# More places for gathered expert rows, in columns borrowed from other tensors

**Profile.** How to read it: one execution, slowest core, us unless ns; L and a number is a source line. 1 busy time by engine, 2 the same in 40 slices (tenths; PEclk the granted TensorE clock), 3 DMA queues, 4 the chain that set the end, 5 groups by cost and what they waited for, 6 DMA issues and landing times.

```text
span 4628.8 us, 54190 instructions
## 1 busy us (share of the span) xinstructions
PE 3646.6 (79%) x19165; PEld 2770.8 (60%) x19165; DVE 2619.4 (57%) x5586; ACT 2381.7 (51%) x4295; POOL 1405.1 (30%) x1160
## 2 busy tenths in 40 slices
PE   7999799994788998776777778798878666666666
PEld 5666576663676666754555566566666555555555
DVE  3565345125667775634674555498542666756744
ACT  3222211013877454754555576656473566666665
POOL 0000000002233232424444323333331445555554
PEclk9999899997999999887888889999888666666666
DMA  2000222346889999989999988999998999999998
GB/s 78 28 28 28 94 83 87 105 122 249 313 331 381 354 369 345 416 342 364 366 342 381 354 336 294 353 411 386 364 413 287 391 389 418 416 420 419 418 406 334
DMA packets 293641, 1390.11 MB, mean 300 GB/s; under 512 B 35112, under 2 KB 100328, under 8 KB 153094
## 3 DMA queue, kind: packets, MB, share of 16 engines
q0 software_dynamic: 158720, 1143.02, 62.1%
q1 hardware_dynamic: 134669, 243.89, 15.2%
HBM read 1353.22 MB, written 33.95 MB: 300 GB/s over the span
## 4 chain that ended last, share of the span: by engine, by line
PE 39%; DMA 24%; ACT 11%; DVE 10%; issue 3%; POOL 1%; SPq 1%; ACTq 0%; DVEq 0%; POOLq 0%
DMA p_ring<-in_peer_uv,p_idx 17%; PE psum L1947 10%; PE psum L1309 7%; DVE p_ring L2015 4%; PE psum L1388 4%; ACT p_ring L1981 4%; PE psum L1313 3%; DMA t_w<-in_w_query 3%; PE psum L929 3%; PE psum L1354 2%; ACT L1976 1%; DVE group L1541 1%; DMA group<-in_x_all 1%; ACT p_act_w L1978 1%; PE psum L944 1%
## 5 line engine op out<-in xcount | busy, mean ns | idle before, releaser
L1927 POOL DMA_INDIRECT p_ring<-in_peer_uv,p_idx x1088 | 1332.9, 1225 | 2574.9 <-PE psum L1947 1901.9
L1947 PE MATMUL psum<-ident,p_ring 128*128 128x128 f32 x8704 | 1485.7, 329 | 773.5 <-ACT p_ring L1981 773.2
L1947 PEld LDWEIGHTS psum<-ident,p_ring 128*128 128x128 f32 x8704 | 1237.3, 171 | 1054.7 <-ACT p_ring L1981 969.2
L2015 DVE CUSTOM_DVE_ANT_0 p_ring<-p_ring,p_xn 128x1024 f32<-128x1024 f32 x1088 | 1324.5, 1220 | 860.3 <-DMA p_ring<-in_peer_uv,p_idx 859.4
L1981 ACT ACTIVATE p_ring<-p_ring,p_act_w 128x1024 f32<-128x1024 f32 x1088 | 1249.7, 1149 | 35.5
L1976 ACT ACTIVATE p_gl<-p_hid 128x1 f32<-128x1 f32 x1088 | 217.0, 199 | 998.8 <-DVE p_hid L2015 997.2
L1309 PE MATMUL psum<-group,t_w 128*128 128x384 f32 (+1 forms) x1344 | 443.0, 473 | 0.2 <-DMA t_w<-in_w_conv 0.2
L1978 ACT ACTIVATE p_act_w<-p_gl,p_w 128x1 f32<-128x1 f32 x1088 | 320.5, 295 | 35.3
L1388 PE MATMUL psum<-group,t_w 128*128 128x384 f32 (+1 forms) x768 | 280.3, 509 | 61.4 <-DMA t_w<-in_w_query 60.2
L1309 PEld LDWEIGHTS psum<-group,t_w 128*128 128x128 f32 x1344 | 246.9, 192 | 125.9 <-issue 5.3
L1388 PEld LDWEIGHTS psum<-group,t_w 128*128 128x128 f32 x768 | 150.3, 208 | 137.7 <-DMA t_w<-in_w_query 63.6
(11 more groups left out here) (315 smaller groups left out, 4025.0 us busy)
## 6 DMA issues: line engine op xcount, KB each, us to landing
t_w<-in_w_merge SPq DMA_DIRECT2D x72, 768.0 KB, 8.3
t_w<-in_w_query SPq DMA_DIRECT2D x48, 576.0 KB, 7.7
p_ring<-in_peer_uv,p_idx POOLq DMA_INDIRECT x1088, 9.6
group<-in_cache_kT SPq DMA_DIRECT2D x64, 256.0 KB, 7.0
group<-in_cache_v SPq DMA_DIRECT2D x64, 256.0 KB, 3.5
t_w<-in_w_conv SPq DMA_DIRECT2D x24, 512.0 KB, 7.7
t_w<-in_w_outs SPq DMA_DIRECT2D x24, 512.0 KB, 7.8
t_w<-in_w_fox SPq DMA_DIRECT2D x24, 512.0 KB, 21.4
```

The lines of the kernel that those rows point to most:

```text
L1927: pool.indirect_dma_start(ring[:, at % RING, :], None, io["peer_uv"], bass.IndirectOffsetOnAxis(ap=idx[:, u, c:c + 1], axis=0)).then_inc(r ...
L1947: last = pe.matmul(acc[u][:, k * P:(k + 1) * P], ring[:, at % RING, D + k * P:D + (k + 1) * P], ident[:, :], start=(c == 0 and k % 4 == 0) ...
L2015: dve.tensor_tensor_reduce(out=ring[:, g, 0:D], in0=ring[:, g, 0:D], in1=xn[:, u, :], scale=1.0, scalar=0.0, op0=ALU.mult, op1=ALU.add, ac ...
```

**Timings so far.**

| | before |
|---|---|
| median of 3 runs | 4639.39 us (4613.4 to 4644.55) |
| the profiled execution | 4631.82 us, its span 4628.8 us |
| TensorE busy (matmuls) | 3646.6 us, 79% |
| VectorE busy | 2619.4 us, 57% |
| ScalarE busy | 2381.7 us, 51% |
| DMA | 1390.11 MB, mean 300 GB/s |
| first and last issue of a gather | 1093.8 us and 4596.9 us |

**Task.**

```python
# per layer
xn = rmsnorm(x); z = xn @ w_in          # conv, HGRN and attention branches, and merge gates
m  = sum_b sigmoid(gate_b) * (branch_b @ w_branch[b])
h  = x + m @ w_out
y  = h + peer(rmsnorm(h))               # final rmsnorm follows
# peer, for a block of tokens xb
q = (xb @ wq); s = q @ keys             # two halves of 128 keys
top_s, pos = top_k(sums of the top 16 of both halves, 16); w = softmax(top_s)
hid = einsum('td,thkd->thk', xb, u[eidx])
act = gelu(hid) * w
out = einsum('thk,thkd->td', act, v[eidx])
```

**Change tried.** The rows of slots may also stand in columns of three large tensors that hold the trunk's groups (`group0`, `group1`, `group2`), while nothing else needs them: one more place (in `group2`) from slot 0 up to slot 317, one (in `group1`) from slot 311 to 415, and three (in `group0`) from slot 429 on, beside the 6 of the ring. The order of the places is worked out when the program is built. The list of free places is first in, first out, and a gather waits for the transposes of the last slot that stood in its place. Some columns move: two weight buffers of the attention, and the order of the three branches' four-column parts in a group (convolution, HGRN, attention becomes HGRN, convolution, attention). Two steps of the trunk get a wait for the last slot that used a borrowed place.

```diff
-                    last = dve.tensor_tensor(keep["branch"][c][:, bass.ds(i + 4, 1), :], ...
+                    last = dve.tensor_tensor(keep["branch"][c][:, bass.ds(i, 1), :], ...
...
+MORE = ((0, SAMPLE + 8), (PLAN1.end + 8, FOX2.start - 12), (FOX2.start + 2, 2000), (FOX2.start + 2, 2000), (FOX2.start + 2, 2000))
+PLACES = RING + len(MORE)
+def places():
+    free, given, uses, last = list(range(RING)), [], {}, {}
+    for at in range(17 * 64):
+        free = [RING + x for x, (first, _) in enumerate(MORE) if first == at] + free
+        while free[0] >= RING and MORE[free[0] - RING][1] <= at:
+            free.pop(0)
+        x = free.pop(0)
+        uses[x] = uses.get(x, 0) + 1
+        given.append((x, uses[x], last.get(x)))
+        last[x] = at
+        free.append(x)
+    return given, last
...
+        given, last_use = places()
+        row = [ring[:, x, :] for x in range(RING)] + [groups[2][:, 3840:5888], groups[1][:, 0:2 * D]] + [
+            groups[0][:, 2 * D * x:2 * D * (x + 1)] for x in range(3)]
...
-        w_fox, w_af = [groups[1][:, 3072:4096], groups[1][:, 6144:7168], groups[2][:, 2560:3584]], hbuf
+        w_fox, w_af = [groups[1][:, 4608:5632], groups[1][:, 6144:7168], groups[2][:, 3840:4864]], hbuf
...
             if g == 2:
+                eng.wait_ge(row_free, after(last_use[RING + 1] + 1))
                 eng.wait_ge(exp_ok, after(DB))
...
                 dve.wait_ge(pv, after(b + 1))
+                dve.wait_ge(row_free, after(last_use[RING] + 1))
...
-                    if at >= RING:
-                        pool.wait_ge(row_free, after(at - RING + 1))
-                    pool.indirect_dma_start(ring[:, at % RING, :], None, io["peer_uv"],
-                                            bass.IndirectOffsetOnAxis(ap=idx[:, u, c:c + 1], axis=0)).then_inc(row_loaded[at % RING], 16)
+                    g, _, before = given[at]
+                    if before is not None:
+                        pool.wait_ge(row_free, after(before + 1))
+                    elif g == RING:
+                        pool.wait_ge(fo_ok, after(12))
+                        pool.wait_ge(lft_ok, after(2))
+                    elif g == RING + 1:
+                        pool.wait_ge(h_stored, after(16 * 6))
+                        pool.wait_ge(xn_ok, after(6))
+                    elif g > RING + 1:
+                        pool.wait_ge(pv, after(DB))
+                    pool.indirect_dma_start(row[g], None, io["peer_uv"],
+                                            bass.IndirectOffsetOnAxis(ap=idx[:, u, c:c + 1], axis=0)).then_inc(row_loaded[g], 16)
```

More of the change, by code:

```diff
@@ L458, in _ @@
                 for c, (off, n) in enumerate(THIRDS):
-                    last = dve.tensor_tensor(keep["branch"][c][:, bass.ds(i + 4, 1), :], o[:, off:off + n].unsqueeze(1),
+                    last = dve.tensor_tensor(keep["branch"][c][:, bass.ds(i, 1), :], o[:, off:off + n].unsqueeze(1),
                                              gate[:, off:off + n].unsqueeze(1), ALU.mult)
@@ L652, in stage_experts @@
         wsum, iota = m.sb("p_wsum", [P, HEADS, 1]), m.sb("p_iota", [P, TOPK])
-        hid, gl, act_w = m.sb("p_hid", [P, RING]), m.sb("p_gl", [P, RING]), m.sb("p_act_w", [P, RING])
+        hid, gl, act_w = m.sb("p_hid", [P, PLACES]), m.sb("p_gl", [P, PLACES]), m.sb("p_act_w", [P, PLACES])
         stat, stat_f = m.sb("t_stat", [P, 3, 2]), m.sb("p_stat_f", [P, 2])
@@ L718, in stage_experts @@
         fox[0] = fox[0][:7] + (cs[:, 0:GW],)
-        row_loaded = [m.sem(f"p_row_loaded{n}") for n in range(RING)]
+        row_loaded = [m.sem(f"p_row_loaded{n}") for n in range(PLACES)]
         w_loaded = [m.sem(f"t_w_loaded{u}") for u in range(3)]
@@ L1312, in units_pe @@
                         elif unit.kind == "M":
-                            last = pe.matmul(value[:, 0:n], wst[k % 3][:, (c - 8) * P:(c - 7) * P], branch[g][:, 4 * plan.parts[unit.n][1] + c - 8, :],
+                            last = pe.matmul(value[:, 0:n], wst[k % 3][:, (c - 8) * P:(c - 7) * P], branch[g][:, (4, 0, 8)[plan.parts[unit.n][1]] + c - 8, :],
                                              start=(c == 8), stop=(c == 11))
@@ L1335, in units_pe @@
                     for i in range(4):
-                        last = pe.matmul(gate[:, 0:n], mean_w[:, :], (branch[g][:, i, :], squares[g][:, i, 0:n])[unit.n],
+                        last = pe.matmul(gate[:, 0:n], mean_w[:, :], (branch[g][:, 4 + i, :], squares[g][:, i, 0:n])[unit.n],
                                          start=(i == 0), stop=(i == 3))
@@ L1418, in units_act @@
                     act.wait_ge(cen_ok, after(g + 1))
-                    act.activation(squares[g][:, :, 0:n], branch[g][:, 0:4, :], ACT.Square).then_inc(sq_ok, 1)
+                    act.activation(squares[g][:, :, 0:n], branch[g][:, 4:8, :], ACT.Square).then_inc(sq_ok, 1)
                 else:
@@ L1431, in swish_act @@
             for i in range(4):
-                act.activation(branch[g][:, i, :], branch[g][:, i, :], ACT.Silu, scale=ln[:, 0, i:i + 1], bias=ln[:, 1, i:i + 1]).then_inc(sw_ok, 1)
+                act.activation(branch[g][:, 4 + i, :], branch[g][:, 4 + i, :], ACT.Silu, scale=ln[:, 0, i:i + 1], bias=ln[:, 1, i:i + 1]).then_inc(sw_ok, 1)
         def rest_act(act, plan):
@@ L1516, in conv_dve @@
                 gate, value = th[unit.z % 2], banks[g][2 + unit.value]
-                streams = [(ext[g][:, :], acc_p[g][:, 0:full], branch[g][:, i, 0:full], full)]
+                streams = [(ext[g][:, :], acc_p[g][:, 0:full], branch[g][:, 4 + i, 0:full], full)]
                 if g == 2:
@@ L1521, in conv_dve @@
                                          value[:, full:n].rearrange("p (b t) -> p b t", b=DB), ALU.mult))
-                    streams.append((ext_s[i % 2], acc_s, branch[g][:, i, full:n].rearrange("p (b t) -> p b t", b=DB), DT))
+                    streams.append((ext_s[i % 2], acc_s, branch[g][:, 4 + i, full:n].rearrange("p (b t) -> p b t", b=DB), DT))
                 dve.tensor_tensor(ext[g][:, HALO:HALO + full], gate[:, 0:full], value[:, 0:full], ALU.mult).then_inc(glu_ok, 1)
@@ L1542, in conv_dve @@
                                                         part, ALU.mult, ALU.add))
-            y = branch[g][:, 0:4, :]
+            y = branch[g][:, 4:8, :]
             mean, var = plan.of("L")
@@ L1946, in _ @@
                     for k in range(KD):
-                        last = pe.matmul(acc[u][:, k * P:(k + 1) * P], ring[:, at % RING, D + k * P:D + (k + 1) * P], ident[:, :],
+                        last = pe.matmul(acc[u][:, k * P:(k + 1) * P], row[given[at][0]][:, D + k * P:D + (k + 1) * P], ident[:, :],
                                          start=(c == 0 and k % 4 == 0), stop=(c == slots - 1 and k % 4 == 3), is_transpose=True,
@@ L1973, in _ @@
                     at = slots_to(t) + c
-                    g = at % RING
+                    g, use, _ = given[at]
                     act.wait_ge(dot_ok, after(at + 1))
@@ L1979, in _ @@
                     act.wait_ge(act_ok, after(at + 1))
-                    act.wait_ge(row_loaded[g], 16 * (at // RING + 1))
-                    act.activation(ring[:, g, D:2 * D], ring[:, g, D:2 * D], ACT.Copy, scale=act_w[:, g:g + 1]).then_inc(v_ok, 1)
+                    act.wait_ge(row_loaded[g], 16 * use)
+                    act.activation(row[g][:, D:2 * D], row[g][:, D:2 * D], ACT.Copy, scale=act_w[:, g:g + 1]).then_inc(v_ok, 1)
                     for x in work:
@@ L2012, in _ @@
                     at = slots_to(t) + c
-                    g = at % RING
-                    dve.wait_ge(row_loaded[g], 16 * (at // RING + 1))
-                    dve.tensor_tensor_reduce(out=ring[:, g, 0:D], in0=ring[:, g, 0:D], in1=xn[:, u, :], scale=1.0, scalar=0.0,
+                    g, use, _ = given[at]
+                    dve.wait_ge(row_loaded[g], 16 * use)
+                    dve.tensor_tensor_reduce(out=row[g][:, 0:D], in0=row[g][:, 0:D], in1=xn[:, u, :], scale=1.0, scalar=0.0,
                                              op0=ALU.mult, op1=ALU.add, accum_out=hid[:, g:g + 1]).then_inc(dot_ok, 1)
```

**Effect.** The edit hardly moved the run time (-0.47%).

The changed kernel takes 4603.89 us (median of 9 runs, 4590.44 to 4618.14) beside 4623.94 us for the kernel before (9 runs, 4613.4 to 4644.55): a ratio of 0.9953, 95% interval 0.9931 to 0.9974. The gain is real and small, about 20 us where 100 us were forecast. The profiled execution of the changed kernel has a span of 4611.5 us (4628.8 us before).

A forecast was written before the change was run, and what follows sets the result against it. The prediction took the ring's places to bound gather starts, with DMA bandwidth limiting the gain: 4639 us less 100 us beside the trunk, 0 from the tail and new waits, gave 4539 us, stated as 4540, range 4450 to 4620.

The forecast's parts named there:

- the ring decides when a gather starts: From the first gathered row to the end; GpSimd waited 1381.9 us for places between 1300 and 3700 us.
- the second: Between 1300 and 3700 us, more places bridge stalls holding about 150 us of idle DMA time; two thirds taken, 100 us.
- The upper bound of 308 us: Between 1300 and 3700 us: 868.12 MB at the tail's 415 GB/s take 2092 us, 308 us less than 2400.
- the tail is saturated and gives nothing: From 3750 us on, one DMA queue is at 98.7% and 415 GB/s, so extra places give nothing.
- new waits for lent columns cost nothing: New waits for the lent columns lie behind work long done: 0 us.
- The strongest way to the other side: Nine gathers in flight delay some 130 weight loads by 1 us each, rows gain nothing: about 4770 us; slower by over 1%: 0.04.

**Why the gain was 20 us and not 100.**

The prediction said that the ring decides when a gather starts, as GpSimd waits over 500 times for a place. That is so, and it says little: GpSimd issues ahead of all others and waits for a place in any ring. It waited 1343 us in the changed kernel too. The wait that counts is that of VectorE for rows, and what the engines would wait for next without it.

The step that failed is the second: that the DMA engines' idle 6 to 7% between 1300 and 3700 us lie in stalls that more places bridge, two thirds of them, 100 us. After the change the DMA share of the stretch with the trunk (slots 0 to 707) was 0.93 as before, at 358 GB/s as before, and the stretch took 2517.6 us in place of 2521.2. The main cause is that the number of places does not pace this stretch. With one place fewer than before (5) it took only 33 us more; with each gathered row halved and 6 places it took 201 us less, and with halved rows the extra places gave only 11 us there.

The stretch falls into parts that answer differently. Single profiles, in us; the last two columns are the kernel before with halved rows, and with whole rows and half of the transposing matmuls:

| slots | DMA share | wait for rows | before | changed | halved rows | half of the transposes |
|---|---|---|---|---|---|---|
| 0 to 243 | 0.93 | 43.8 | 838.8 | 836.5 | 800.3 | 803.5 |
| 243 to 427 | 0.94 | 275.2 | 685.0 | 700.2 | 607.2 | 721.8 |
| 427 to 519 | 0.86 | 22.8 | 337.2 | 333.8 | 326.5 | 323.1 |
| 519 to 621 | 1.00 | 36.2 | 333.8 | 342.3 | 324.0 | 341.4 |
| 621 to 707 | 0.90 | 153.2 | 326.4 | 304.9 | 262.3 | 326.8 |

VectorE waited for rows mostly in slots 243 to 427 and 621 to 707, and there halved rows gave 142 of their 201 us. In slots 243 to 427 a place more or less did not touch the wait: it was 260.5, 275.2 and 268.5 us with 5, 6 and 7 places, and 176.1 us with halved rows. Asking for rows earlier did not help there; fewer bytes did, by faster rows and by weights that TensorE no longer waited for (58.4 us for query weights over the stretch, 4.9 with halved rows). In the other slots the extra places took VectorE's waits for rows from 103 to some 25 us, and the time there went from 1509.8 to 1512.6 us: other work was waited for instead. At least in slots 0 to 243 and 427 to 519 TensorE's ordered work is part of it, as they got 35 and 14 us shorter with half of the transposing matmuls. The average DMA share of 94% hid this, and the share of each part does not tell it either: at 1.00, in slots 519 to 621, halved rows gave only 10 us. A kernel with the moved columns and new waits but 6 places wasn't run, so their own cost is not known apart.

One part of that step was right: in output projection and queries of group 2 the stalls were bridged in part: VectorE's waits for rows went from 153.2 to 111.8 us, the DMA share from 0.90 to 0.94, and 326 us became 305. With the three late places opened only after the trunk, that stretch took 331 us again, and 329 with five places; no profile without these places came near 305 us, so they are its cause.

The upper bound of 308 us from 415 GB/s took for granted that the stretch could run at the tail's throughput. The tail moves rows of 8 KB almost alone; the stretch mixes them with weights and with packets under 2 KB (63,763 of its 192,244), and had 358 GB/s at a busy share of 0.93, or 385 at a full one by an estimate in proportion.

That the tail is saturated and gives nothing was right but for 10 us, 7 of them in its first 61 slots; over 3750 to 4500 us 415 GB/s became 419. With halved rows, where its queue had room (76.3% busy), the same places gave 63 us of 767. The Trainium skill, DMA: Bandwidth & Descriptors, Measured, has 425 GB/s for transfers of 16 MB on a single core; the tail's 419 GB/s are 1.4% under it.

That new waits for lent columns cost nothing was not seen to be wrong: no wait by them stands out in the trace. The slots 243 to 427 took 700 us in place of 685, and 693 with the same 7 places in another run, but single profiles differ by some 10 us in such stretches with no cause (slots 243 to 303 took 226 and 216 us in two runs that are the same program with 7 places up to there, 226 with 6 and 215 with 5), so whether the seventh place costs something there stays open.

The strongest way to the other side named in advance was that deep queues of gathers delay weight loads. One load did come late: the convolution weights at slot 519 took 22.2 us in place of 10.7, TensorE waited 11.7 us for them, and slots 519 to 621 took 342 us in place of 334. But the same load took 20.2 us with five places and 21.6 us with six and half of the transposing matmuls, and 12.4 us with six in another run, so the deeper queue isn't shown as its cause. The way was priced at 1 us for each of 130 loads; the median load of merge weights stayed at 8.9 us, that of query weights went from 8.4 to 8.6, and TensorE's waits for query weights stayed at 58 us. The Trainium skill, DMA: Bandwidth & Descriptors, Issuing engines are not separate DMA queues, says that transfers of all issuing engines run on the same 16 DMA engines and interleave. The traces agree: the median load of convolution weights, issued by SyncE, took 8.2 us beside whole rows gathered by GpSimd, and 4.8 us beside halved ones.

**What to carry to other kernels.**

Before a deeper prefetch is built, find out whether the depth is the limit: take one buffer away. If that costs little, as here (a sixth of the places for 1.3% of the stretch), one more will hardly bring much. Read the waits of the consumer, stretch by stretch, beside the DMA share of the same stretch: where the consumer waits for data while the DMA engines have idle time, a buffer can help (22 us in slots 621 to 707), though it need not (slots 243 to 427). A busy DMA engine alone says little: at a share of 1.00 half of each row gave 10 us of 334, and at 0.90 and 0.94, where the rows were waited for, 64 of 326 and 78 of 685. And before one late load is put down to the change, look for the same load in every other trace: here it was as late with fewer places.

**What the runs showed of the hardware.**

With half of the slots' transposing matmuls gone and the bytes unchanged, TensorE's granted clock over slots 0 to 707 fell from 0.89 to 0.82, and matmuls that are 24% fewer took 9% less time. In slots 303 to 427 it fell from 0.82 to 0.67, and 128 matmuls of the sample attention, which were not changed, took 824 ns each in place of 645. In the tail, with the same cut, it fell from 0.64 to 0.51, where 0.5 is the lower of its two levels (1.2 GHz). Work taken from TensorE, which paused for data, was partly given back as a slower clock.

With each gathered row halved from 8 KB to 4 KB, the median landing of a gather went from 9.3 to 5.2 us beside the trunk: most of the landing time went with the bytes. Over the whole tail, 5 places gave 381 GB/s, 6 gave 412 and 9 gave 417; with halved rows 6 gave 270 and 9 gave 295.
